# Hybrid encoder block: router product moved by one block, transposes moved in the last stage, a rewritten search step, and fewer loads at the beginning

### What does this kernel compute?

```python
h = rms_norm(x, norm1_g)
z = h @ w_in
gates = sigmoid(z[..., c3:] + b_gate)
y_conv = conformer_conv(z[..., :c1], z[..., c1:c2], ...)     # conv 31, LayerNorm, silu, product
y_pool = multiscale_pool(z[..., c2:c3], w_pool, pool_scale)
merged = gates[..., :D] * y_conv + gates[..., D:] * y_pool
x = x + merged @ w_out
h2 = rms_norm(x, norm2_g)
aff = softmax(h2 @ w_router)                                 # 16 experts
top_val, top_idx = top_k(swapaxes(aff, 1, 2), 256)           # each expert takes 256 of 2048 tokens
x = x + scatter_add(top_val * swiglu_expert(h2[top_idx]))
g = sigmoid(rms_norm(x, norm3_g) @ w_ple_gate + b_ple_gate)
x = x + g * rms_norm(p @ w_ple, ple_norm_g)
out = rms_norm(x, final_g)
```

### What does the change do?

Stage C: the router is divided in two. Its transposes stay behind the output products, and its product follows the gate products of the next channel block. Last stage: the transposes of the next tile come between the two halves of the gate products, and ScalarE waits for the second half. Search: the update after the count has two operations in place of four; two others, which don't need the count, stand before it. Beginning: GpSimd issues the loads of Wco, Wpool and Wout after the fourth tile's norm, and ScalarE no longer waits for the first small loads. The casts of expert 0's weights go from GpSimd to ScalarE, with a semaphore of their own.

```diff
 # loads (SyncE), expert weights
-                if ch >= NST:
-                    e.wait_ge(sem["wc"], ch - NST + 1)
+                if ch >= 12 + NST:
+                    e.wait_ge(sem["wc"], ch - NST - 11)
+                elif ch >= NST:
+                    e.wait_ge(sem["w0"], ch - NST + 1)
...
 # GpSimd
-        for k in range(4):
-            e.dma_start(out=Wco[:, k, :], in_=w_co[k * 128:(k + 1) * 128, :]).then_inc(sem["wrest"], 16)
-        for g in range(4):
-            e.dma_start(out=Wpool[:, g, :], in_=w_pool[g, :, :]).then_inc(sem["wrest"], 16)
-        for k in range(8):
-            e.dma_start(out=Wout[:, k, :], in_=w_out[k * 128:(k + 1) * 128, :]).then_inc(sem["wrest"], 16)
         for s in range(NSEQ):
...
                 mixing_root(4 * (n % 8), "ssq", "sroot", "rstd", n)
+                if n == 3:
+                    for k in range(4):
+                        e.dma_start(out=Wco[:, k, :], ...)
+                    for g in range(4):
+                        e.dma_start(out=Wpool[:, g, :], ...)
+                    for k in range(8):
+                        e.dma_start(out=Wout[:, k, :], ...)
...
         e.dma_start(out=lower[:], in_=lower_d).then_inc(sem["rtl"], 16)
-        for c in range(12):
-            cast(0, c)
...
 # TensorE, stage C
-            def router(n):
+            def router_transposes(n):
                 e.wait_ge(sem["h2"], n + 1)
...
                     r = e.transpose(out=psb(6)[:, k * 128:(k + 1) * 128], in_=h2t[n % 2][:, k * 128:(k + 1) * 128], identity=ident_bf[:])
                 r.then_inc(sem["tr2"], 1)
+
+            def router_product(n):
+                r = None
                 e.wait_ge(sem["h2T"], n + 1)
...
                         out_products(n)
                         if n > 16 * s:
-                            router(n - 1)
-            router(16 * s + 15)
+                            router_transposes(n - 1)
+                    m = 4 * (b - 1) + j // 2
+                    if m >= 2 and j % 2 == 0:
+                        router_product(16 * s + m - 2)
+            router_product(16 * s + 14)
+            router_transposes(16 * s + 15)
+            router_product(16 * s + 15)
...
 # TensorE, last stage
-                r = e.matmul(psf(2 + 2 * s2 + h), lhsT=ones_row[0:1, :], rhs=bple_row[0:1, h * 512:(h + 1) * 512], start=False, stop=True)
-            r.then_inc(sem["gm"], 1)
-            if i + 1 < 32:
-                final_transposes(i + 1)
+                e.matmul(psf(2 + 2 * s2 + h), lhsT=ones_row[0:1, :], rhs=bple_row[0:1, h * 512:(h + 1) * 512], start=False, stop=True).then_inc(sem["gm"], 1)
+                if h == 0 and i + 1 < 32:
+                    final_transposes(i + 1)
...
 # ScalarE
-        e.wait_ge(sem["su"], 16 * 4)
-        e.wait_ge(sem["sw"], 16 * 3)
-        e.wait_ge(sem["setup"], 4)
...
+        for c in range(12):
+            e.wait_ge(sem["wl%d" % (c % NST)], 16 * (c // NST + 1))
+            e.activation(out=WE[0][c // 4][:, 2 * (c % 4):2 * (c % 4) + 2, :], in_=stage[c % NST][:], func=AF.Copy).then_inc(sem["w0"], 1)
         e.wait_ge(sem["rtb"], 16)
...
 # VectorE, search
             e.tensor_tensor(out=mask[:], in0=affs[:], in1=rows(cand), op=ALU.is_ge).then_inc(sem["rm"], 1)
+            rstep(e.scalar_tensor_tensor(out=tmp2[:], in0=half[bit % 2][:], scalar=-0.5 if bit < 23 else -1.0, in1=cand[:], op0=ALU.mult, op1=ALU.add))
+            rstep(e.tensor_scalar(out=half[(bit + 1) % 2][:], in0=half[bit % 2][:], scalar1=0.5, scalar2=None, op0=ALU.mult))
             count(nk)
             nk += 1
-            rstep(e.tensor_scalar(out=tmp1[:], in0=cnt[:], scalar1=CAP - 0.5, scalar2=0.5 if bit < 23 else 1.0, op0=ALU.is_ge, op1=ALU.subtract))
-            rstep(e.tensor_tensor(out=tmp2[:], in0=tmp1[:], in1=half[:], op=ALU.mult))
-            rstep(e.tensor_tensor(out=cand[:], in0=cand[:], in1=tmp2[:], op=ALU.add))
-            rstep(e.tensor_scalar(out=half[:], in0=half[:], scalar1=0.5, scalar2=None, op0=ALU.mult))
+            rstep(e.scalar_tensor_tensor(out=tmp1[:], in0=cnt[:], scalar=CAP - 0.5, in1=half[bit % 2][:], op0=ALU.is_ge, op1=ALU.mult))
+            rstep(e.tensor_tensor(out=cand[:], in0=tmp2[:], in1=tmp1[:], op=ALU.add))
```

More of the change, by code:

```diff
@@ L54 @@
            "rm", "rn", "rs", "one", "hin", "hix", "dg1", "tix", "idx",
-           "trg", "xTa", "xTd", "wc", "eg", "eu", "sge", "hid", "dn", "ya", "yd",
+           "trg", "xTa", "xTd", "wc", "w0", "eg", "eu", "sge", "hid", "dn", "ya", "yd",
            "g3", "fc", "fq", "fr", "h3", "pbf", "trf", "tcp", "gm", "em", "sig", "gtp", "eq", "em1", "er", "t2", "x3", "oq", "or", "ot"]
@@ L220, in build @@
     ones_bf = rm.take("ones_bf", [128, 128], BF16)
-    base2, cand, half, cnt, tmp1, tmp2, need = [rm.take(n, [128, 32], F32)
-                                                for n in ("base2", "cand", "half", "cnt", "tmp1", "tmp2", "need")]
+    base2, cand, half0, half1, cnt, tmp1, tmp2, need = [rm.take(n, [128, 32], F32)
+                                                        for n in ("base2", "cand", "half0", "half1", "cnt", "tmp1", "tmp2", "need")]
+    half = (half0, half1)
     fw = Bump(nc, base, 8 * K, 56 * K)
@@ L386, in pool_program @@
                 mixing_root(4 * (n % 8), "ssq", "sroot", "rstd", n)
+                if n == 3:
+                    for k in range(4):
+                        e.dma_start(out=Wco[:, k, :], in_=w_co[k * 128:(k + 1) * 128, :]).then_inc(sem["wrest"], 16)
+                    for g in range(4):
+                        e.dma_start(out=Wpool[:, g, :], in_=w_pool[g, :, :]).then_inc(sem["wrest"], 16)
+                    for k in range(8):
+                        e.dma_start(out=Wout[:, k, :], in_=w_out[k * 128:(k + 1) * 128, :]).then_inc(sem["wrest"], 16)
                 if n % 16 in (4, 7, 10):
@@ L663, in pe_program @@
                 e.wait_ge(sem["wb1"], 16 * (nconv(ex) + 1))
+            elif ex == 0:
+                e.wait_ge(sem["w0"], 12)
             else:
-                e.wait_ge(sem["wc"], 12 * ndirect(ex) + 8)
+                e.wait_ge(sem["wc"], 12 * ndirect(ex) - 4)
             for f in range(8):
@@ L684, in pe_program @@
                 e.wait_ge(sem["wb2"], 16 * (nconv(ex) + 1))
-            else:
-                e.wait_ge(sem["wc"], 12 * ndirect(ex) + 12)
+            elif ex > 0:
+                e.wait_ge(sem["wc"], 12 * ndirect(ex))
             for q in range(4):
@@ L903, in act_program @@
                 square_x2(i + 2)
-            e.wait_ge(sem["gm"], i + 1)
+            e.wait_ge(sem["gm"], 2 * i + 2)
             if i >= 2:
@@ L1157, in dve_program @@
             rstep(e.scalar_tensor_tensor(out=base2[:], in0=tmp1[:], scalar=1.0, in1=base2[:], op0=ALU.add, op1=ALU.mult))
-        rstep(e.tensor_scalar(out=half[:], in0=base2[:], scalar1=0.5, scalar2=None, op0=ALU.mult))
-        rstep(e.tensor_tensor(out=cand[:], in0=base2[:], in1=half[:], op=ALU.add))
+        rstep(e.tensor_scalar(out=half[1][:], in0=base2[:], scalar1=0.5, scalar2=None, op0=ALU.mult))
+        rstep(e.tensor_tensor(out=cand[:], in0=base2[:], in1=half[1][:], op=ALU.add))
         for bit in range(1, 24):
             e.tensor_tensor(out=mask[:], in0=affs[:], in1=rows(cand), op=ALU.is_ge).then_inc(sem["rm"], 1)
+            rstep(e.scalar_tensor_tensor(out=tmp2[:], in0=half[bit % 2][:], scalar=-0.5 if bit < 23 else -1.0, in1=cand[:], op0=ALU.mult, op1=ALU.add))
+            rstep(e.tensor_scalar(out=half[(bit + 1) % 2][:], in0=half[bit % 2][:], scalar1=0.5, scalar2=None, op0=ALU.mult))
             count(nk)
             nk += 1
-            rstep(e.tensor_scalar(out=tmp1[:], in0=cnt[:], scalar1=CAP - 0.5, scalar2=0.5 if bit < 23 else 1.0, op0=ALU.is_ge, op1=ALU.subtract))
-            rstep(e.tensor_tensor(out=tmp2[:], in0=tmp1[:], in1=half[:], op=ALU.mult))
-            rstep(e.tensor_tensor(out=cand[:], in0=cand[:], in1=tmp2[:], op=ALU.add))
-            rstep(e.tensor_scalar(out=half[:], in0=half[:], scalar1=0.5, scalar2=None, op0=ALU.mult))
+            rstep(e.scalar_tensor_tensor(out=tmp1[:], in0=cnt[:], scalar=CAP - 0.5, in1=half[bit % 2][:], op0=ALU.is_ge, op1=ALU.mult))
+            rstep(e.tensor_tensor(out=cand[:], in0=tmp2[:], in1=tmp1[:], op=ALU.add))
         e.tensor_tensor(out=mask[:], in0=affs[:], in1=rows(cand), op=ALU.is_ge).then_inc(sem["rm"], 1)
```

### What did one profiled run look like?

One profiled execution on the slowest core, in us unless ns is written; L12 is line 12 of the kernel. 1 busy time (PEld: TensorE's weight loads), 2 busy tenths in 40 slices (PEclk: granted clock), 3 DMA queues, 4 the chain that ended last, 5 costly groups with the idle time before them and its releaser, 6 DMA issues.

```text
span 2625.1 us, 28456 instructions; the slowest of 8 cores (2596.0 to 2625.1 us)
## 1 busy us (share of the span) xinstructions
PE 1909.4 (73%) x9236; PEld 872.0 (33%) x9236; DVE 1040.2 (40%) x1505; ACT 716.0 (27%) x1060; POOL 670.4 (26%) x644
## 2 busy tenths in 40 slices
PE   3667768777557596587762129998889898886886
PEld 1333323333223242243330014444434344332332
DVE  1355434333325635443336652221212121125887
ACT  1210223333322002333430022221212121115775
POOL 3101000000111100000003005463545455344665
PEclk9788988888768798798885569999999899898999
DMA  9907201652394270044227108999999999984453
GB/s 184 149 11 100 29 0 41 113 105 80 110 156 88 44 85 0 32 81 93 73 84 226 61 17 249 266 273 266 283 263 274 275 272 271 283 177 146 163 163 111
DMA packets 144289, 373.93 MB, mean 142 GB/s; under 512 B 14992, under 2 KB 50704, under 8 KB 144144
## 3 DMA queue, kind: packets, MB, share of 16 engines
q1 hardware_dynamic: 88896, 268.97, 32.0%
q0 software_dynamic: 55248, 103.14, 25.6%
HBM read 348.57 MB, written 107.22 MB: 174 GB/s over the span
## 4 chain that ended last, share of the span: by engine, by line
PE 40%; DMA 18%; DVE 16%; issue 10%; ACT 7%; SPq 5%; POOL 3%; DVEq 1%; POOLq 0%; ACTq 0%
PE ps L492 12%; DMA stage<-w_exp_gate 8%; PE ps L542 7%; SPq L304 3%; PE ps L694 3%; PE ps L723 3%; DMA stage<-w_exp_down 3%; PE ps L672 3%; DMA WA<-w_in 3%; PE ps L677 3%; DMA stage<-w_exp_up 3%; PE ps L598 2%; PE ps L581 2%; SPq L311 1%; POOL we L352 1%
## 5 line engine op out<-in xcount | busy, mean ns | idle before, releaser
L492 PE MATMUL ps<-hT,WA 128*128 128x512 bf16 x1792 | 453.9, 416 | 82.5 <-ACTq L254 56.3
L352 POOL CAST we<-stage 128x2048 bf16<-128x2048 f32 x132 | 256.7, 1948 | 207.1 <-DMA stage<-w_exp_gate 102.0
L362 POOL TENSOR_SCALAR st<-st 128x1 f32<-128x1 f32 x64 | 13.4, 210 | 1154.9 <-ACT h2t L807 936.5
L542 PE MATMUL ps<-vpad,dg 128*128 128x512 bf16 x992 | 223.7, 388 | 101.2 <-DVE dg L1020 101.2
L492 PEld LDWEIGHTS ps<-hT,WA 128*128 128x128 bf16 x1792 | 186.4, 105 | 332.5 <-issue 160.9
L672 PE MATMUL ps<-xgT,we 128*128 128x512 bf16 x1024 | 243.6, 381 | 1.4 <-DVE xgT L1227 1.0
L677 PE MATMUL ps<-xgT,we 128*128 128x512 bf16 x1024 | 242.3, 379 | 0.0
L694 PE MATMUL ps<-we,hidT 128*128 128x512 bf16 x1024 | 238.2, 390 | 4.0 <-DVE hidT L1236 4.0
L1236 DVE TENSOR_TENSOR hidT<-ps,sge 128x512 bf16<-128x512 f32 x128 | 88.5, 691 | 356.6 <-PE ps L677 351.0
L864 ACT ACTIVATE sge<-ps 128x512 f32<-128x512 f32 x128 | 76.5, 597 | 361.4 <-PE ps L672 349.9
L542 PEld LDWEIGHTS ps<-vpad,dg 128*128 128x128 bf16 x992 | 98.0, 99 | 227.3 <-issue 115.3
(11 more groups left out here) (191 smaller groups left out, 2413.6 us busy)
## 6 DMA issues: line engine op xcount, KB each, us to landing
stage<-w_exp_gate SPq DMA_DIRECT2D x44, 1024.0 KB
stage<-w_exp_up SPq DMA_DIRECT2D x44, 1024.0 KB
stage<-w_exp_down SPq DMA_DIRECT2D x44, 1024.0 KB
we<-w SPq DMA_DIRECT2D x15, 2048.0 KB, 38.8
xtA<-x SPq DMA_DIRECT2D x40, 512.0 KB, 10.8
acc_scr<-x1t SPq DMA_DIRECT2D x32, 512.0 KB, 2.7
x<-acc_scr SPq DMA_DIRECT2D x32, 512.0 KB, 4.4
out<-ot SPq DMA_DIRECT2D x32, 512.0 KB, 4.8
```

Source lines behind the costliest of these rows:

```text
L352: e.tensor_copy(out=WE[ex % 2][c // 4][:, 2 * (c % 4):2 * (c % 4) + 2, :], in_=stage[ch % NST][:]).then_inc(sem["wc"], 1)
L492: r = e.matmul(psf(bank), lhsT=W[:, k, c0:c0 + 128], rhs=hT[:, k, b * 512:(b + 1) * 512], start=(k == 0), stop=(k == 7))
L542: r = e.matmul(psf(G % 4), lhsT=dg[i % 2][:, k, :], rhs=vpad[:, i, b * 512 + k: b * 512 + k + 512], start=(k == 0), stop=(k == 30))
```

### How fast was the old version?

| | before |
|---|---|
| time, median of 3 (lowest, highest) | 2624.49 us (2623.09, 2668.1) |
| the profiled execution: its time, span of its slowest core | 2626.63 us, 2625.1 us |
| spans of the eight cores | 2596.0 to 2625.1 us |
| mean granted TensorE clock of the eight cores | 0.868 to 0.876 |
| busy: TensorE, VectorE, ScalarE, GpSimd | 1909.4, 1040.2, 716.0, 670.4 us |

### Did it help?

The kernel now needs 5.4% less time.

The kernel after takes 2482.24 us (median of 4 runs, 2479.99 to 2484.85) against 2624.39 us (2623.09 to 2668.1): a ratio of 0.946, 95% interval 0.9442 to 0.9479, or 5.4% faster. The profiled execution has spans of 2457.4 to 2478.4 us, and the slowest core is core 5 again, so both traces are read on the same core.

The account below looks back on a forecast made before the run. In the merge stages it took a ring of about 14.1 us a pair, just above TensorE's own 13.7, as the bound. Terms -132 -15 -5 -3 +13 = -142 us gave 2484 us, range 2462 to 2518.

Parts of the forecast that it names:

- the sum: Whole kernel: -132 -15 -5 -3 +13 = -142 us, so 2484 us; faster by over 2% given 0.95.
- the part of the clock in it: Merge stages: after the 5.2 us wait the clock has fallen; sixteen gate products take 5.5 us, the following sixteen 3.6.
- -132 us predicted: Two merge stages: copy of h2T covered by the next block's gates, 6 us for each of 11 pairs in two sequences.
- The last four pairs stay: End of each merge stage: the last four pairs of channel blocks, without gates, stay as they were.
- the ring through sigmoids, merge, norm, exp, square and copy: Merge stages: this ring comes to about 14.1 us a pair, so 14.4 was taken in place of 20.4.
- -20 us predicted: Search: about -15 us from two fewer small VectorE operations and perhaps -5 from taking the casts off GpSimd.
- the 15 that were predicted: Search: two of four small VectorE operations after the count go, 4.4+2.8+5.7+2.8, about -15 us.
- 5 us expected: Search: taking the casts off GpSimd may give 5 us more.
- +13 us predicted: Last stage: transposes inside the gate products free nothing and cost +0.4 us a tile, +13 us.
- a ring of waits: Last stage: gates, sigmoid, GpSimd multiply, t2, spanning two tiles; lengthened by +0.4 us a tile.
- -3 us predicted: Start of the kernel: it waits for w_in, whose loads stay first; -3 us.
- The danger named: Merge stages: denser products granted only the low clock, a pair about 27 us, kernel about 2770 us; slower given 0.02.

### Why was the prediction right, and where its terms were off?

The kernel was predicted at 2484 us and took 2482.24, but the sum was better than its terms. The gain of the merge stages was put 14 us too large, the gain of the search 5 us too small, and the loss of the last stage 10 us too large. That they made up for each other to within 2 us is luck. The mechanisms behind these three terms were the ones measured, but two small losses in the merge stages were left out.

**Main cause.** In a merge stage TensorE transposes a normed tile, ScalarE copies the result to the tile h2T, and TensorE multiplies h2T by the router's weights. TensorE no longer stands idle for that copy, as the gate products of the next channel block lie between. With the router's product moved alone, the kernel before became 118 us faster (ratio 0.955, interval 0.952 to 0.9579), of 142 us for the whole change. A pair of channel blocks repeats in 14.0 us in place of 20.3 (means of ten pairs), and the idle time before the router product fell from 134.0 to 43.3 us. The prediction named this mechanism and the part of the clock in it: sixteen gate products behind the wait took 5.52 us at a granted clock of 0.63, and now take 3.61 at 1.00. The clock alone was measured too: with the order as before and the wait filled by 22 products without use, a pair took 18.5 us, and the kernel took 30 us less than before (ratio 0.9885, interval 0.9842 to 0.9928, or 19 to 41 us). So about a quarter is the clock and about three quarters are the wait.

**The merge stages were mis-sized: -132 us predicted, -118 measured.** The prediction counted 11 pairs at 6 us in each sequence, and left the first product and the end of the stage as they were. There are 10 pairs: from the first to the eleventh router product the trace has 202.5 us before (470.7 to 673.23) and 140.2 after (468.4 to 608.63), 6.2 us a pair. The eleventh product comes where no gate products are left to stand before it, and it still waits; this is it in the timeline of the kernel after, with the output products behind it:

```profile
608.63 0.36 PE L571 MATMUL ps<-wr,h2T 128*128 128x16 bf16 x8 [4.89 <-ACT h2T L822]
608.90 5.11 PE L604 MATMUL ps<-Wout,mg 128*128 128x512 bf16 x16
```

"The last four pairs stay" was also not quite so. Two of their four sets of output products went from 3.61 us to 5.30 and 4.92 us (granted clock 0.67 and 0.72 in place of 1.00), while the first, at 5.11 us in place of 5.57, is slow in both. So this end of the stage grew by 2.6 us (from that product to the next stage's first load, 39.35 to 41.92). And the first router product comes 1.6 us later in its stage, behind one more set of gate products (67.8 in place of 66.2 us). So a stage gains 62.3 - 2.6 - 1.6 = 58.1 us, and not 66. For a pair, TensorE's own work was estimated at 13.7 us and the ring through sigmoids, merge, norm, exp, square and copy at 14.1 us, and 14.4 was taken. 14.0 was measured, of which TensorE waits for the copy 0.5 us on average.

**The search was under-sized: -20 us predicted, -25.0 measured.** The step made shorter by two operations gave 13.3 us for the 15 that were predicted. The rows behind these 15 held some blocked time themselves: the halving of the step took 248 ns on average with the casts beside it and 181 without, which is 1.5 us. The casts taken off GpSimd were the term that was off: 5 us expected, 11.7 us measured when they alone were moved (116.7 to 105.0 us for the 32 steps). In eleven of twelve casts of 1.9 us one operation of VectorE was held up until the cast ended, 11.9 us in all, and the means showed it before the change: masks of 837 ns among others of 692. The Trainium skill, SBUF — State Buffer, "Who interferes with whom", says that VectorE and GpSimd contend only for one shared pair of ports, which is an exclusive lock: whoever issues first has it for the whole instruction, and the other is fully blocked. The trace agrees: a VectorE operation of 0.19 us began 0.22 us after a cast, took 1.72 us and ended 0.05 us after it; and a cast that began 0.18 us after a mask took 2.27 us in place of 1.89.

**The last stage's loss was over-sized: +13 us predicted, +2.8 measured.** The prediction held that putting a tile's transposes between the two halves of the gate products would free nothing and lengthen a ring of waits. That it would free nothing was right: VectorE's copy of the transposes (tile h3T) starts right after the final scaling on VectorE in both kernels, so the earlier transposes are not waited for. That it lengthens a ring which spans two tiles was right as well, but by less. From the first gate product to the sigmoid it is 4.51 us before and 5.06 to 5.07 after, +0.55 and not +0.9. The 0.9 was the sum of the durations of the transposes, which overlap with what stands behind them: the second half of the gate products starts 2.71 us after the first in place of 2.14. And 0.41 of it came back in the next link: GpSimd's multiply fell from a median of 2.76 to 2.35 us, as the timelines of one tile show, before and then after:

```profile
2504.00 1.89 PE L723 MATMUL ps<-Wpg,h3T 128*128 128x512 bf16 x8 [1.40 <-DVE pT L1266]
...
2508.51 1.02 ACT L908 ACTIVATE gt<-ps 128x1024 f32<-128x1024 f32 x1 [1.52 <-PE ps L724]
...
2508.95 1.28 DVE L1272 SCALAR_TENSOR_TENSOR ot<-x,st,fgb 128x1024 f32<-128x1024 f32 x1
...
2509.67 2.77 POOL L465 TENSOR_TENSOR gt<-gt,pgb 128x1024 f32<-128x1024 f32 x1 [2.00 <-ACT gt L908]
```

```profile
2354.54 1.89 PE L736 MATMUL ps<-Wpg,h3T 128*128 128x512 bf16 x8 [1.58 <-DVE pT L1279]
...
2359.48 1.28 DVE L1285 SCALAR_TENSOR_TENSOR ot<-x,st,fgb 128x1024 f32<-128x1024 f32 x1
2359.61 1.02 ACT L920 ACTIVATE gt<-ps 128x1024 f32<-128x1024 f32 x1 [2.26 <-PE ps L737]
...
2360.67 0.68 DVE L1277 COPY h3T<-ps 128x1024 bf16<-128x1024 bf16 x1
2360.77 2.35 POOL L468 TENSOR_TENSOR gt<-gt,pgb 128x1024 f32<-128x1024 f32 x1 [2.74 <-ACT gt L920]
```

Before, the multiply begins 0.56 us ahead of the end of the final scaling (2509.67 against 2510.23) and takes 0.42 us more. After, it begins when the scaling has ended. It had been waiting inside its own duration, so a start that comes later costs less than it seems. What is left, 0.14 us per ring of two tiles, makes about 2 us for 32 tiles. With the transposes put back behind both halves of the gate products, 31 steps took 228.7 us against 230.7, and the multiply was back at 2.76 us. That it is the scaling that holds it up shows in how the two durations go together. With no overlap the multiply takes 2.35 us; with an overlap of 0.26 us it takes 2.47, with 0.55 us 2.76, with 0.84 us 3.05 and with 1.19 us 3.40. That is always the overlap less 0.14 us on top, in the tiles of three kernels: before, after, and with the transposes put back. The Trainium skill, in the same section of SBUF — State Buffer, says that a VectorE instruction with two inputs in SBUF contends with a GpSimd instruction that reads SBUF, and the trace agrees: the scaling reads x and a gain from there, and the multiply its two inputs.

**The start: -3 us predicted, -3.9 on this core.** This isn't settled to the microsecond, since no run has this part alone. The prediction had the start wait for w_in, whose loads stay first, and gave it 3 us. The loads of three weight matrices did move behind those of w_in and of the first four tiles of x (the first of Wco was issued at 39.65 us in place of 8.05; there are as many loads as before), but on this core w_in landed later all the same, and the first input product began at 51.53 us in place of 46.97. The gain came later in the stage. The start of the convolution stage, as the mean of the eight cores, is 208.9 to 209.9 us in the four traces with the old beginning (before, and the three experiments on the kernel before) and 206.5 and 207.7 us in the two with the new one. So the new one is worth some 2 us, while single cores lie between 202.2 and 218.9 us. The 2.6 us of the expert stage are within what core and run make of it: that stage takes 785.1 to 793.6 us in these six traces.

**The other side.** The danger named was that denser products would get only the low clock, with a pair of 27 us. The granted clock of the first merge stage rose instead, from 0.86 to 0.95, and a pair took 14.0 us. The Trainium skill, TensorE: Matmul & The Clock Gate, "What's actually happening", says that the throttled state is the default and that activity releases the engine from it. The run with the filled wait agrees: with unused products in the wait and the order of the work as before, the clock of that stage was 0.97, and the gate products ran at 3.61 us per sixteen.

### What carries over to other kernels?

When an engine that runs its program in order waits for another engine's copy of what it has just made, put work that is ready between the two halves; here this was worth 6.2 us each time, about three quarters for the wait and one quarter for the clock that fell in it. Count the places where such work is really there: the eleventh router product of each stage kept its 4.9 us wait. And before a cost is put on a ring of waits, look at whether the next link is already blocked inside its own duration, since a mean or a median above that of the undisturbed operation is time that can come back when either partner moves.

### What did the hardware show beyond that?

The same wait went with both levels of TensorE's clock. In the end of the first merge stage, output products that followed a wait of 2.87 us took 3.61 us per sixteen at a granted clock of 1.00 in the kernel before (at 682.55 and 689.67), and 5.30 and 4.92 us at 0.67 and 0.72 in the kernel after (at 617.52 and 626.35), behind waits of 2.87 us too. The length of the last wait alone doesn't tell the clock of what follows.

All eight cores ran dense products at the high level of the clock at once: on the slowest core, in the chain of waits, sixteen products of 128x512 in 3.45 us, 216 ns each, close to 512 columns at 2.4 GHz, and the expert stage's stretch of 1580 to 1715 us in the kernel before has a granted clock of 0.98 to 1.00 on every one of the eight cores. In the kernel after it is 0.97 to 1.00 from 1434 to 1570 us.
